# Three units of U rows as half units in the attention heads of latent steps, V units later

### What is the reference?

```python
def peer_ffn(h, lp):
    q = (xt @ lp["peer_wq"]).reshape(n_tok, PEER_HEADS, 2, PEER_HALF)
    s = jnp.einsum("thmd,mhnd->thmn", q, lp["peer_keys"])
    v1, i1 = lax.top_k(s[:, :, 0], PEER_TOPK)
    v2, i2 = lax.top_k(s[:, :, 1], PEER_TOPK)
    ...
    top_s, pos = lax.top_k(cand_s, PEER_TOPK)
    idx = jnp.take_along_axis(cand_i, pos, axis=-1)
    g = jax.nn.softmax(top_s, axis=-1)
    ...
        act = jnp.einsum("td,thkd->thk", xb, u_tab[ib])
        return jnp.einsum("thk,thkd->td", jax.nn.gelu(act) * gb, v_tab[ib])
```

### Which lines change?

Six half units (two rows each) of U units 20 to 22 enter the heads of a latent step. The V units that stood there move behind, to the queries and the top-k; the later U units keep their points and get numbers three higher, until U ends in the second part of the queries. The tiles hn that are lent as places for rows are given back at V row 32 instead of 40.

```diff
--- before.py
+++ after.py
@@ -45,13 +45,14 @@
 
 
 UNIT = 4
+HALVES = {"l": (0, UNIT // 2), "r": (UNIT // 2, UNIT)}
 OTHER_TAPS = (0, 1, 3, 4)
 LOT = 64
 SHARE = 16
 QUAD = 32
 LENT_FROM, LENT_UNTIL = 16, 96
 SCORED_FROM, BEGUN_UNTIL = 80, 16
-TURNED_FROM, TURNED_UNTIL = 28, 40
+TURNED_FROM, TURNED_UNTIL = 28, 32
 LAG = 19
 GAP = 3
 
@@ -453,8 +454,8 @@
             for name, events in plan.items():
                 if name is None:
                     after_step[k] = len(stream)
-                stream += [(kind, ek, t, r) for kind, ek, t, i in events if kind in "uv"
-                           for r in range(i * UNIT, (i + 1) * UNIT)]
+                stream += [("v" if kind == "v" else "u", ek, t, i * UNIT + r) for kind, ek, t, i in events if kind in "ulrv"
+                           for r in range(*HALVES.get(kind, (0, UNIT)))]
         first_v = next(key for key in stream if key[0] == "v")
         row_no = {key: n for n, key in enumerate(stream)}
         slots = [held[:, :] for held in rows]
@@ -1848,13 +1849,13 @@
                 st = steps[k]
                 n = st.X + t
                 col = n * PICKS
-                if kind == "u":
-                    if i == 0:
+                if kind in "ulr":
+                    if kind == "u" and i == 0:
 
                         settle()
                         V.tensor_copy(h_kept[:, :], hn[n][:, :]).then_inc(*mark("h_kept", k, t))
                         dve.wait_ge(*after("h_kept", k, t))
-                    for r in range(i * UNIT, (i + 1) * UNIT):
+                    for r in (i * UNIT + r for r in range(*HALVES.get(kind, (0, UNIT)))):
                         held, landed, count = row("u", k, t, r)
                         dve.wait_ge(landed, count)
                         V.tensor_tensor_reduce(held, held, h_kept[:, :], 1.0, 0.0, ALU.mult, ALU.add,
@@ -1963,13 +1964,13 @@
     ("in", 2): "u0 u1 u2", ("in", 3): "u3 u4 u5", ("in", 4): "u6 u7 u8 u9", "dt": "u10 u11", "conv": "u12 u13",
     ("decay", 0): "u14 u15", ("mixed", 0): "g0 u16", ("seg", 0): "w0 s0 s1", ("decay", 1): "u17",
     ("segs", 1): "v0", ("mixed", 1): "v1 u18", ("seg", 1): "u19",
-    ("head", 0): "v2", ("head", 1): "v3", ("head", 2): "v4 v5", ("head", 3): "s2 v6", ("head", 4): "v7 v8",
-    ("head", 5): "s3 v9", ("head", 6): "v10", "ends": "v11 v12", "wo": "u20 u21",
-    ("part", 0): "u22", ("mid", 0): "u23", ("mid", 1): "u24 u25", ("wq", 0): "u26 u27", ("wq", 1): "u28 u29",
-    ("wq", 2): "u30 u31 g1 v13", ("wq", 3): "w1 s4 v14", ("ps", 0): "v15 v16", ("choose", 0, 0): "v17",
-    ("choose", 0, 1): "s5 v18 v19", ("choose", 0, 2): "v20", ("choose", 0, 3): "v21", ("choose", 0, 4): "s6 v22",
-    ("choose", 0, 6): "v23 v24", ("choose", 0, 7): "s7 v25 v26", ("ps", 1): "v27", ("choose", 1, 0): "v28 v29",
-    ("choose", 1, 1): "v30", ("choose", 1, 2): "v31", ("exp", 1): "x0"}
+    ("head", 0): "v2", ("head", 1): "l20 v3", ("head", 2): "r20 v4", ("head", 3): "s2 l21", ("head", 4): "r21 v5",
+    ("head", 5): "l22 v6", ("head", 6): "r22 v7", "ends": "v8", "wo": "u23 u24",
+    ("part", 0): "u25", ("mid", 0): "s3 u26", ("mid", 1): "u27 u28", ("wq", 0): "u29 u30", ("wq", 1): "u31 v9",
+    ("wq", 2): "g1 v10 v11", ("wq", 3): "w1 s4 v12", ("ps", 0): "v13 v14", ("choose", 0, 0): "v15",
+    ("choose", 0, 1): "s5 v16 v17", ("choose", 0, 2): "v18", ("choose", 0, 3): "v19", ("choose", 0, 4): "s6 v20 v21",
+    ("choose", 0, 6): "v22 v23", ("choose", 0, 7): "s7 v24 v25", ("ps", 1): "v26", ("choose", 1, 0): "v27 v28",
+    ("choose", 1, 1): "v29", ("choose", 1, 2): "v30", ("choose", 1, 3): "v31", ("exp", 1): "x0"}
 
 BESIDE_OPENING = {"h": "u0 u1", ("in", 0): "u2 u3 u4", ("in", 1): "u5", ("in", 2): "u6 u7", ("in", 3): "u8 u9", ("in", 4): "u10"}
```

### What does the profiler show before the change?

The page is one execution under the profiler, slowest core; times in us unless marked ns, Lnnn a source line. Parts: engine busy times, 40 slices in busy tenths (PEclk is TensorE's granted clock), DMA queues, the critical chain, the costliest instruction groups (busy, mean ns, idle before and its releaser), DMA issues.

```text
span 2741.2 us, 20652 instructions
## 1 busy us (share of the span) xinstructions
PE 1555.1 (57%) x6676; PEld 680.4 (25%) x6676; DVE 1541.8 (56%) x4131; ACT 271.6 (10%) x667; POOL 1461.5 (53%) x1540
## 2 busy tenths in 40 slices
PE   6897757696233554446547676868600444553566
PEld 3363423361011210113312352354100000000112
DVE  0358864855896546564370956575596744456401
ACT  1321222010000110100000032111000000000000
POOL 0005445536465666665556625545656666666664
PEclk9998878896565666667768787979655565666668
DMA  9979988989699999999979978988979999999996
GB/s 376 410 310 377 400 331 296 376 307 358 236 384 412 404 394 364 368 412 412 402 277 364 386 304 324 336 309 295 372 278 375 345 370 382 368 371 382 346 372 263
DMA packets 238045, 969.43 MB, mean 354 GB/s; under 512 B 26314, under 2 KB 28746, under 8 KB 227954
## 3 DMA queue, kind: packets, MB, share of 16 engines
q0 software_dynamic: 221184, 805.40, 76.8%
q1 hardware_dynamic: 16754, 162.71, 14.6%
HBM read 964.87 MB, written 3.15 MB: 353 GB/s over the span
## 4 chain that ended last, share of the span: by engine, by line
DVE 28%; PE 26%; issue 18%; POOL 11%; another core or an unknown queue 9%; DMA 5%; ACT 3%; SPq 0%; DVEq 0%; ACTq 0%; POOLq 0%
PE acc L1070 9%; DVE ring L1860 6%; PE psum L1024 6%; POOL work L689 5%; POOL ring L689 4%; DVE work L1860 3%; PE psum L790 3%; PE psum L780 3%; DVE work L1449 2%; DVE work L1446 2%; POOL wring L689 1%; DMA ring<-peer_v_in,vidx 1%; DVE wring L1860 1%; DMA ring<-peer_u_in,idx 1%
## 5 line engine op out<-in xcount | busy, mean ns | idle before, releaser
L689 POOL DMA_INDIRECT ring<-peer_u_in,idx x415 | 394.3, 950 | 491.1 <-DVE idx L1552 206.4
L1860 DVE CUSTOM_DVE_ANT_0 ring<-ring,h_kept 128x1024 f32<-128x1024 f32 x415 | 488.3, 1217 | 147.4 <-DMA ring<-peer_u_in,idx 86.8
L689 POOL DMA_INDIRECT ring<-peer_v_in,vidx x392 | 378.4, 965 | 315.0 <-issue 97.2
L1070 PE MATMUL acc<-ring,vw 128*32 128x512 f32 x1412 | 340.7, 804 | 254.7 <-issue 90.6
L1070 PE MATMUL acc<-work,vw 128*32 128x512 f32 x852 | 217.0, 814 | 295.4 <-DVE vw L1841 153.0
L1860 DVE CUSTOM_DVE_ANT_0 work<-work,h_kept 128x1024 f32<-128x1024 f32 x220 | 261.7, 1218 | 161.8 <-DMA work<-peer_u_in,idx 110.7
L689 POOL DMA_INDIRECT work<-peer_v_in,vidx x267 | 251.7, 943 | 152.3 <-issue 68.0
L689 POOL DMA_INDIRECT work<-peer_u_in,idx x220 | 207.7, 944 | 108.5 <-issue 61.1
L1024 PE MATMUL psum<-work,wring 128*128 128x256 f32 (+1 forms) x896 | 182.9, 364 | 65.0 <-issue 62.7
L780 PE MATMUL psum<-wring,work 128*128 128x512 f32 (+1 forms) x432 | 171.2, 551 | 22.5 <-issue 10.1
L1024 PEld LDWEIGHTS psum<-work,wring 128*128 128x128 f32 x896 | 156.7, 212 | 96.3 <-issue 78.6
(11 more groups left out here) (243 smaller groups left out, 2028.5 us busy)
## 6 DMA issues: line engine op xcount, KB each, us to landing
wring<-w_in_in SPq DMA_DIRECT2D x17, 2048.0 KB
wring<-peer_wq_in SPq DMA_DIRECT2D x14, 2048.0 KB
wring<-mod_w_in SPq DMA_DIRECT2D x10, 2048.0 KB
ring<-mod_w_in SPq DMA_DIRECT2D x9, 2048.0 KB, 11.8
wring<-w_out_in SPq DMA_DIRECT2D x8, 2048.0 KB
work<-mod_w_in SPq DMA_DIRECT2D x5, 2048.0 KB, 14.0
ring<-peer_u_in,idx POOLq DMA_INDIRECT x415
ring<-peer_v_in,vidx POOLq DMA_INDIRECT x392
```

Source lines behind the costliest of these rows:

```text
L689: nc.gpsimd.indirect_dma_start(slots[slot_of[n]], None, table, bass.IndirectOffsetOnAxis(ap=at[:, col + r:col + r + 1], axis=0))\
L1070: ins = mm(acc[half][lane:lane + QUAD, :], w[:, at:at + QUAD], two[j - pair][0][:, half * CHUNK:(half + 1) * CHUNK], start=(r == 0), stop= ...
L1860: V.tensor_tensor_reduce(held, held, h_kept[:, :], 1.0, 0.0, ALU.mult, ALU.add, dots[:, dots_at(k, t) + r:dots_at(k, t) + r + 1]).then_inc ...
```

### How long did it take before?

| | |
|---|---|
| time, median of 3 runs | 2759.0 us (2753.19 to 2771.35) |
| profiled execution | 2742.97 us, span 2741.2 us |
| TensorE | 1555.1 us busy, 57% of the span |
| VectorE | 1541.8 us, 56% |
| GpSimd | 1461.5 us, 53% |
| ScalarE | 271.6 us, 10% |
| DMA | 969.43 MB, mean 354 GB/s |
| gathers' queue | 805.40 MB, 76.8% of 16 engines' span |

### Did it help?

Change in run time: +0.8%.

The changed kernel takes 2777.56 us against 2754.64 us (medians of 14 runs each), a ratio of 1.008 with a 95% interval of 1.0055 to 1.0106: slower by 0.8%, some 23 us. That is 5.6 us above the top of the predicted range. The profiled execution has 2777.96 us. The profiled execution before has 2742.97 us, less than the fastest of the 14 (2746.97 us), so the two traces lie 35 us apart and the medians 22.9 us.

A forecast was written before the change was run, and what follows sets the result against it. TensorE and the softmax chain bound the heads, TensorE the queries, VectorE the top-k, with busy DMA engines. Per latent step -3 - 2 + 3.8 + 1 = about 0; likeliest -2 us: 2757 us, range 2740 to 2772.

The forecast's parts named there:

- the top-k term: In the top-k: two more units gathered with the DMA at 0.96, seventh share waits; 0 to 3 us, say 1.
- Queries: In the queries: second query chunk lands sooner, 2 us won; TensorE with 4 V units instead of 2, 3.8 us more.
- Heads: In the heads: four V units fewer on TensorE, worth 7.1 us, of which 3 us remain beside VectorE's added rows.
- The rival: U halves wait on VectorE in the softmax chain, shares wait 6 us in the top-k; 2779 us; no chance given.

### Why was the prediction wrong?

**The main cause.** In the change TensorE has used two V units (8 rows) fewer by the end of the queries, and V rows that aren't used hold the places that GpSimd wants to fill. So 8 gathers fewer are out when the top-k begins (192 against 200), and they must be issued in the top-k, which has little room for them: the DMA is busy for 0.96 of its time there, and 48 gathers took 68 us, 1.42 us each, so 8 gathers are 11.3 us. The first tile's top-k became longer by 12.0 us in the first latent step and by 11.7 us in the second, together 23.7 us. The medians lie 22.9 us apart, the two profiled executions 35 us; most of what is left of those is lost in the heads of the second latent step.

Two runs show that the late V units are the cause. With V alone two units late and the heads untouched the kernel lost the same (ratio 1.0086, 1.0069 to 1.0104; the change itself 1.008, 1.0055 to 1.0106). With the changed heads kept and V caught up inside the queries nothing was lost (1.0009, 0.9986 to 1.0032). The profiled execution of each kernel, against that before, in the first and in the second latent step:

| kernel | gathers at the end of the queries | first tile's top-k, us | from the first scores to the second tile's top-k, us |
|---|---|---|---|
| the change | 8 fewer | +12.0, +11.7 | +16.1, +15.8 |
| the change, the weights' shares moved behind | 8 fewer | +14.9, +12.7 | +18.9, +16.7 |
| V alone two units late | 8 fewer | +19.2, +20.0 | +15.1, +15.9 |
| V alone one unit late | 4 fewer | +3.8, +3.6 | +1.7, +1.6 |
| the change, V caught up inside the queries | as many | -0.3, +1.6 | +3.8, +5.9 |

So the product of 8 gathers and 1.42 us fits the change, and is no law: the same deficit came to 19 and 20 us of top-k where the queries held no V unit, half of it to under 4 us. What holds in both latent steps of all eight traces is the pace: the first tile's top-k lasts 1.45 to 1.51 us for each gather that is issued in it (37 in 55.8 us before, 46 in 67.7 us after, in the first latent step). What sets that pace is open. GpSimd's issues follow each other every 1.24 us when it doesn't wait, which alone is 57 of the 67.7 us, and the DMA moved 400 GB/s, gathers and other loads together, at 480 to 517 us of the kernel before but 362 in the top-k; no run separates GpSimd's own issue from the DMA.

**The step that failed** is the top-k term. The prediction said that two more units must be gathered in the top-k with the DMA at 0.96, that the seventh share of the weights waits, and that this is worth "0 to 3 us, say 1" a step. The place and the eight gathers were right; the size was 12.0 and 11.7 us, and the shares that wait are the fifth and sixth already. Only a wait of one share was priced; the eight gathers themselves were named and got no price. That the shares are only where the bill is presented was seen when they alone were moved behind: the waits of the first latent step went from 7.46 and 9.13 us to 5.55, 0 and 27.96 us, and the time stayed (1.008).

**Queries.** Forecast: TensorE 3.8 us longer for two more V units. Measured: from the first scores to the last the kernel after loses 4.1 us in both latent steps. This term held. Forecast: the second query chunk lands earlier by 2 us, since fewer gathers compete. Measured: 4.6 us won between output projection and first scores in both steps, and ScalarE's wait of 12.35 us for the product behind that chunk is one of 5.35 us:

```profile
549.52 0.66 ACT L1113 ACTIVATE work<-psum 128x256 f32<-128x256 f32 x2 [5.35 <-remote]
```

The place and the direction held, the size was twice as large; that fewer gathers competed was not tested by a run of its own.

**Heads.** Forecast: 3 us won of the 7.1 that four V units cost TensorE. Measured: 3.7 us lost up to the norms behind the last head in the first latent step, 1.1 us up to the end of the output projection. This term had the wrong sign. TensorE was busy 52.76 us in the heads against 52.78 with three V units more, because its granted clock went from 0.79 to 0.68, between the levels of 1.2 and 2.4 GHz; a V unit at the lower level took 3.57 us where two had at the higher. The prediction had taken its 7.1 us from that cheapest pair; single units on the same chain took 2.23 to 3.49 us. What the heads lost is idle time of TensorE, 22.8 us in place of 18.8. Its two longest gaps between the V units and a head's product of weights and values are 6.70 and 4.14 us in place of 3.69 and 3.63. Whether VectorE's half units, which stand in the chain of the softmax, made the gaps, and whether the gaps took the clock, was not separated.

In the second latent step the heads lost 13 us, with the clock down from 0.87 to 0.70 and, in it, 9.69 us in which ScalarE waited for something the profile doesn't name. It isn't the chance of one execution: the four kernels with half units lost 11.1 to 13.1 us in these heads, the other three between -3.8 and +8.8. Behind the heads most is regained, and with V caught up the changed kernel is as fast as before, so heads, projection and queries together cost nothing that can be measured there. How much the heads cost alone was not isolated, as the run meant for it, with the V units placed between heads and queries, lost 2.2% by a cost of its own.

**The rival.** The strongest way to the slower side that the prediction named, 2779 us by U halves waiting for rows in the softmax chain and shares waiting 6 us, came within 2 us of the result for half a reason, which is partly luck: the shares waited, and longer (7.46 and 9.13 us in the first latent step), but no U half in the heads waited for its row there. It had no chance of its own, and the top of the range, 2772 us, left it out.

**The two lent tiles** given back earlier, which the prediction didn't speak of, cost nothing: with that alone the kernel took 0.9979 (0.9956 to 1.0002) of the time before.

TensorE's products run in program order: the Trainium skill, "TensorE: Matmul & The Clock Gate", section "Step-by-step: what each phase is for", says that matmuls "stay in program order". The traces agree: with V units placed beside the output projection, TensorE stood 14.97 us until the rows of one of them had landed, and the transposes behind it started only then.

### What carries over to other kernels?

When work moves between stages that share a prefetch ring, count the transfers issued at each stage's border in both plans; a deficit at the entry of a stage that gathers at its full pace lengthens that stage, wherever the waits then show. The deficit times the time per transfer is a first estimate (11.3 us for 12.0 here) and was off by a factor of 1.5 to 1.8 in two other runs (19.2 and 20.0 us for the same deficit, 3.8 and 3.6 us for half of it). A consumer whose program keeps it away from the oldest places of the ring stops the whole gather queue, so a stage in which the consumer is busy with other things but the DMA is not (here 0.78 in the queries) is the one to interleave with small consuming pieces. Work that is taken from a stage with gaps may give no time back: here the granted clock was lower and the busy time the same.

### What was not expected of the hardware?

- The V units put into the queries came nearly free. With six of them in place of two (kernel before) the queries' 60 us window has the clock at 1.00 and TensorE at 57.12 us busy, the DMA at 0.90. From the first scores to the last that kernel loses 4.1 us in the first latent step, as the changed kernel with four of them does, but from the end of the output projection to the last scores that kernel takes 93.7 us, the kernel before 97.0.
- In the heads, 48 TensorE records fewer gave the same 52.8 us of busy time at a clock of 0.68 in place of 0.79.
- Stretches in which an engine stands still with no releaser in the profile occur in both kernels: 6.20 us and 5.30 us on VectorE in the top-k before, 9.69 us on ScalarE in the second latent step's heads after. Their cause stays open.
